# The feed-forward up projection: two copies and an accumulating transfer in place of a copy and an add

## The diff under test

ACT now copies both parts of up out of the banks: the first into `up_high`, which lies in the first 512 columns of `xn`, the second into `prod`. Both copies count `up_rest`. GpSimd waits for both and issues a transfer from `up_high` to `prod` that adds to what stands there (128 partitions of 2 KB, 256 KB in all). DVE's add goes, and `up_sum` is now counted by that transfer, 16 for each. PE waits at the head of a step for the two copies and for the sum of gate, instead of for the sum of up. DVE's `product` waits for the transfer.

```diff
+        up_high = xn[:, 0, 0:512].rearrange("p (k c) -> p k c", k=2)
@@ block.gpsimd
+            def up_added(b, l, e):
+                f = ffn_no(b, l, e)
+                for stp in range(1, FF_STEPS):
+                    pool.wait_ge(up_rest, 2 * (WIDE * f + stp))
+                    pool.dma_start(prod[:, :, :], up_high, accum_op=ALU.add).then_inc(up_sum, 16)
+
             for l in range(DEPTH):
+                up_added(0, l, 0)
...
+                up_added(0, l, 1)
+            for l in range(DEPTH):
+                for e in range(2):
+                    up_added(1, l, e)
@@ block.scalar, up_low
                     act.wait_ge(act_lo, FF_STEPS * f + step)
+                    act.activation(up_high, ps[:, G + 2:G + 4, 0:SEQ], ACT.Copy).then_inc(up_rest, 1)
                     act.activation(prod[:, :, :], ps[:, G + 2:G + 4, SEQ:2 * SEQ], ACT.Copy).then_inc(up_rest, 1)
@@ block.tensor, step_
-                    pe.wait_ge(up_sum, WIDE * f + step - 1)
+                    pe.wait_ge(up_rest, 2 * (WIDE * f + step - 1))
+                    pe.wait_ge(gate_sum, WIDE * f + step - 1)
@@ block.vector, sums and product
-                    dve.wait_ge(up_rest, WIDE * f + stp)
-                    dve.tensor_tensor(prod[:, :, :], ps[:, G + 2:G + 4, 0:SEQ], prod[:, :, :], ALU.add).then_inc(up_sum, 1)
...
-                    dve.wait_ge(up_sum, WIDE * f + stp)
+                    dve.wait_ge(up_sum, 16 * (WIDE * f + stp))
```

## The program it belongs to

```python
def swiglu(h, w_gate, w_up, w_down):
    return (jax.nn.silu(h @ w_gate) * (h @ w_up)) @ w_down

for l in range(DEPTH):
    x = x + 0.5 * swiglu(rms_norm(x, ffn1_norm[l]), ffn1_w_gate[l], ffn1_w_up[l], ffn1_w_down[l])
    x = x + hybrid_mixer(...)
    x = x + memory_cross_attention(...)
    x = x + 0.5 * swiglu(rms_norm(x, ffn2_norm[l]), ffn2_w_gate[l], ffn2_w_up[l], ffn2_w_down[l])
return rms_norm(x, final_norm)
```

## Baseline

| What | Value |
|---|---|
| Median of 2 runs | 2333.55 us (2333.45 to 2333.64) |
| Span of the profiled execution | 2332.8 us |
| PE busy | 2318.1 us, 99% |
| DVE busy | 1550.0 us, 66% |
| ACT busy | 1194.5 us, 51% |
| POOL busy | 17.6 us, 1% |
| Mean granted TensorE clock | 0.999 |
| HBM traffic over the span | 183 GB/s, DMA engines busy 57% |

### Its profile

How to read it: one execution, slowest core, us unless ns; L and a number is a source line. 1 busy time by engine, 2 the same in 40 slices (tenths; PEclk the granted TensorE clock), 3 DMA queues, 4 the chain that set the end, 5 groups by cost and what they waited for, 6 DMA issues and landing times.

```text
span 2332.8 us, 34527 instructions
## 1 busy us (share of the span) xinstructions
PE 2318.1 (99%) x13587; PEld 2000.9 (86%) x13587; DVE 1550.0 (66%) x1454; ACT 1194.5 (51%) x1207; POOL 17.6 (1%) x15
## 2 busy tenths in 40 slices
PE   9999999999999999999999999999999999999999
PEld 8888889888888898888888888888888888888887
DVE  6667866666666677666667666476667667467666
ACT  5446456544544565655445445655445445565444
POOL 0000010000000001000000000000000000000000
PEclk9999999999999999999999999999999999999999
DMA  8656544555556564536556565546565556555653
GB/s 297 195 188 179 158 145 154 179 191 191 187 190 197 174 186 148 177 129 216 191 180 228 187 195 191 162 149 209 192 192 188 188 193 194 180 163 170 200 188 118
DMA packets 330987, 428.02 MB, mean 183 GB/s; under 512 B 17608, under 2 KB 296400, under 8 KB 330640
## 3 DMA queue, kind: packets, MB, share of 16 engines
q1 hardware_dynamic: 324832, 412.73, 55.3%
q10 hardware_dynamic: 6064, 13.98, 1.7%
HBM read 425.61 MB, written 1.05 MB: 183 GB/s over the span
## 4 chain that ended last, share of the span: by engine, by line
PE 97%; DVE 2%; ACT 1%; DMA 0%; issue 0%; ACTq 0%; DVEq 0%
PE ps L1144 25%; PE ps L1030 18%; PE ps L1031 18%; PE ps L1032 18%; PE ps L1148 13%; PE ps L1043 1%; PE ps L1343 0%; DVE wlo L1710 0%; PE ps L1412 0%; PE ps L1422 0%; DMA xres<-in_x 0%; PE ps L1569 0%; PE ps L1383 0%; PE ps L1263 0%; ACT arena L888 0%
## 5 line engine op out<-in xcount | busy, mean ns | idle before, releaser
L1710 DVE TENSOR_TENSOR wlo<-raw,whi 128x2048 fp32r<-128x2048 f32 x390 | 892.9, 2291 | 495.9 <-ACT whi L518 495.4
L518 ACT ACTIVATE whi<-raw 128x2048 fp32r<-128x2048 f32 x392 | 746.6, 1906 | 592.7 <-PE ps L1032 364.7
L1144 PE MATMUL ps<-hT,whi 128*128 128x512 f32 x2560 | 610.8, 390 | 0.0
L1144 PEld LDWEIGHTS ps<-hT,whi 128*128 128x128 f32 x2560 | 474.9, 188 | 95.1
L1030 PE MATMUL ps<-whi,hT 128*128 128x512 f32 x920 | 368.7, 401 | 1.3 <-DVE hT L2232 1.1
L1032 PE MATMUL ps<-whi,hT 128*128 128x512 f32 x920 | 359.4, 391 | 0.0
L1031 PE MATMUL ps<-wlo,hT 128*128 128x512 f32 x920 | 358.7, 390 | 0.0
L1148 PEld LDWEIGHTS ps<-hT,wlo 128*128 128x128 f32 x2560 | 329.3, 191 | 13.1
L1148 PE MATMUL ps<-hT,wlo 128*128 128x256 f32 x2560 | 333.3, 283 | 0.0
L1030 PE MATMUL ps<-whi,aT_hi 128*128 128x512 f32 x640 | 250.0, 391 | 0.0
L1031 PE MATMUL ps<-wlo,aT_hi 128*128 128x512 f32 x640 | 249.9, 391 | 0.0
(11 more groups left out here) (299 smaller groups left out, 1906.0 us busy)
## 6 DMA issues: line engine op xcount, KB each, us to landing
raw<-in_w_ffn SPq DMA_DIRECT2D x264, 512.0 KB, 4.3
raw<-in_w_in SPq DMA_DIRECT2D x144, 512.0 KB, 4.8
raw<-in_ffn_w_down SPq DMA_DIRECT2D x88, 512.0 KB, 4.2
raw<-in_ffn_w_up SPq DMA_DIRECT2D x86, 512.0 KB, 4.0
raw<-in_ffn_w_gate SPq DMA_DIRECT2D x86, 512.0 KB, 4.9
raw<-in_w_out SPq DMA_DIRECT2D x32, 512.0 KB, 4.1
gain<-in_gains ACTq DMA_DIRECT2D x16, 512.0 KB
raw<-in_cross_wk SPq DMA_DIRECT2D x16, 512.0 KB, 4.4
```

The lines of the kernel that those rows point to most:

```text
L518: act.activation(whi[:, s, :, 0:cols], raw[:, s, :, 0:cols], ACT.Copy).then_inc(hi_ready, 1)
L1144: pe.matmul(ps[:, G + n, :], whi[:, s, k, n * P:(n + 1) * P], both[k], start=first and k == 0, stop=False, skip_group_check=True)
L1710: dve.tensor_tensor(wlo[:, s, :, 0:cols], raw[:, s, :, 0:cols], whi[:, s, :, 0:cols].bitcast(F32), ALU.subtract).then_inc(lo_ready, 1)
```

## Timing with the edit

Slower: a run takes 1.2% more time than it did.

| What | Before | After |
|---|---|---|
| Median of 2 runs, us | 2333.55 (2333.45 to 2333.64) | 2361.02 (2360.51 to 2361.52) |
| Ratio to before | | 1.0118, 95% interval 1.0088 to 1.0147 |
| Span of the profiled execution, us | 2332.8 | 2358.7 |
| PE busy, us | 2318.1 | 2326.4 |
| DVE busy, us | 1550.0 | 1508.7 |

The changed kernel is 1.2% slower, 27.5 us by the medians and 25.9 us by the profiled spans. The medians are the better measure of the change: in every execution of the kernel before that has both numbers on record, the time is 1.8 to 2.1 us above the span, so the profiled span of 2332.8 belongs to an execution of about 2334.8 us, and those at the median have spans near 2331.4. The 0.75 us that stood around the span were the distance between two different executions. The forecast was 2364.3 us.

What follows compares the result with a forecast made beforehand. PE, busy 99% of the span, was taken as the bound. Seven block ends at 4.8 - 0.73 and the last at 4.1 - 1.88 gave 30.7 us, on 2332.8 plus 0.75 around the span 2364.3 us; range 2343 to 2386.

Steps and rivals of the forecast that it cites:

- The parts that cost nothing: DVE's 80 adds removed, PE's earlier release at a step's head, and ACT's 80 more copies: 0 us each.
- The transfer in the loop: 72 loop steps: cost 0, covered by PE's pair of wide units as long as T stays within 11.3 us.
- T: Time from the end of ACT's second copy until DVE can start `product`; the prediction is wrong outside 2 to 7 us.
- The transfer in step 10: Last step of the 8 blocks, covered only by the previous down unit: 28.5 + 2.2 = 30.7 us.
- T - 1.88: PE's wait before the last down unit; in the last block, with no next stage, the whole cost, 2.2 us.
- T - 0.73: Cost of each of the other 7 block ends, in two waits, the second 1.15 us; 28.5 us in all.
- The price T: Adding transfer counted as 512 KB: 4.8 us at the 7 passages, 4.1 us in the last block.
- The Trainium skill's price: Fixed 2.0 us and 436 GB/s: 2.6 us for 256 KB, 13.8 us for the whole; prices neither addition nor company.
- The clock: Rival: TensorE's clock falls in the new gaps before the last down unit, 4.4 us more, 2369; about even odds.
- Hidden: Rival: the transfer at block ends lands by T = 0.73 and costs nothing, 2333 to 2335 us; chance 0.03.
- faster: Rival: PE's earlier release at a step's head wins time, at most all 14.7 us without a matmul, 2319; chance 0.01.
- slower by more than 2%: Rival, a long transfer at block ends: T from 6.7 us; T = 8 gives 57 us, 2391; chance 0.20.

Runs made afterwards that it cites:

- doubled transfer: Transfers in the 72 loop steps only, DVE adding in step 10; one plain copy, waited for, ahead of each adding transfer: 2367.49 us, ratio 1.0146.
- fourfold one: Transfers in the 72 loop steps only, DVE adding in step 10; three plain copies ahead of each adding transfer: 2700.85 us (one run).

## Review

### Why the prediction was right, point by point

- *The parts that cost nothing.* Right. DVE's add gone, the second copy, PE's earlier release: behind the start the lag did not move between the block ends by more than 0.05 us, and the kernel with the change in the loop alone has a ratio of 1.0001.
- *The transfer in the loop.* Right in its cost, and the limit of 11.3 us for T was confirmed to some 0.15 us by the doubled transfer; the fourfold one is held by another chain, T + 4.62 us a step. Most of this cover was needed: T reached 9.27 us in the loop, outside the 2 to 7 us beyond which the prediction called itself wrong (it read T in step 10, where it held), and only the cover made that harmless. What I had not seen is step 9: its `product` delays DVE's sum for step 10, where there is little slack, and its limit is 8.4 us. With T at 4.0 to 4.7 in step 9 this did not matter.
- *The transfer in step 10.* Right. The last block cost 1.68 where T - 1.88 is 1.71. The four ends without a fall of the clock, of blocks 1, 3, 5 and 7, cost 3.29, 3.32, 3.25 and 3.49, where T - 0.73 is 3.26, 3.30, 3.24 and 3.47. The passage has a loss behind the first wait, and taking DVE's late split away left T - 1.88. But it does not show as forecast, as 7 waits of about 1.15 us for the first split of turned pieces: at the four ends without a fall PE waits for `xn` (1.9 us in all) and for that split (1.1 us in all), at the three with a fall for neither. Nor is the sum of these waits the whole difference: with the 15.2 us for `rest` they are 18.2 of the 27.2 us; the other 9 lie in what the profile shows as PE's busy time.
- *The price T.* The mis-sized term. I took 4.8 at a passage and 4.1 in the last block; measured were 3.97 to 4.50, mean 4.18, and 3.59. I counted an addition as twice the bytes and took the weight load's time for it. The runs show a plain 256 KB copy at 2.57 us, 1.0 for the addition, and 0.3 to 0.5 for a load beside the adding transfer. With the measured T the sum is 24.2 + 1.7 = 25.9 us, not 30.7.
- *The Trainium skill's price* (DMA: Bandwidth & Descriptors, Anatomy of one DMA) of 2.6 us for such a transfer: the plain copy in the last block, 2.57 us, agrees, and the adding one, 3.59, shows what the page leaves out. The 13.8 us that it gave for the whole are 13 below the 27.2 measured.
- *The clock.* It fell at three of seven ends; I had it at about even odds and left it out of the sum. Each such end cost 0.42 to 0.44 us over T - 0.73, where 0.41 was forecast. Three times 0.4 make 1.3 us. The last block, where nothing would have hidden it, had no fall. The 1.5 us of the full price showed when the second wait was taken away. The page TensorE: Matmul & The Clock Gate of the Trainium skill (Why this matters for your kernels) warns of idle gaps between bursts of matmuls. The trace agrees that a gap can bring the fall, but the waits here, 2.5 to 2.7 us, are shorter than the gaps that the page names.
- *The sum.* 24.2 + 1.7 for T and 1.3 for the clock: 27.2 us at the block ends, where the medians have 27.5. The 3.3 us between forecast and median are T's size, 4.8 too much, less the clock's 1.3 that the sum left out, and 0.2 that nothing here explains. So the number is nearer than its terms were: two errors of opposite sign cancel in part, which is luck. The "0.75 us around the span" did no harm, because it only led back to the median.
- *The rivals.* No adding transfer at a block's end in the changed kernel had T below 3.5 or above 6. Hidden and faster are out. What would have made it slower by more than 2% is shown by the two transfers in series at the block's end: T near 7, with the clock's falls, gives 1.0246.

### What to carry to other kernels

A transfer that stands in for a short operation costs nothing as long as the engine that waits has work of its own in between, here 11 us of matmuls in the loop, and its full latency less the slack where the program leaves the loop; 8 of 80 places made the whole loss. Look for the last iteration first, and for the one before it, whose lateness the in-order engines carry on. And before work is taken from an engine, ask whether its work was ever waited for. This add was not: with it gone from the 72 loop steps the time is the same within 0.1%, so there was nothing for the change to win.

### What the runs showed of the hardware

- A plain SBUF to SBUF transfer of 128 rows of 2 KB took 2.5 to 2.6 us from the end of the producing instruction to the start of the consuming one on free DMA engines, and 3.6 to 3.7 us on the mean of seven places beside a weight load (3.4 to 4.0 one by one). One that adds took 3.6 us, and 4.0 to 4.2 on the mean.
- Whether GpSimd or ACT issued the plain one hardly mattered, in one run of each: 0.04 us alone, 0.13 beside loads. I had expected 0.7. GpSimd's instruction takes 0.54 us for a plain one and 0.86 for an adding one.
- Two such transfers in series took 10.9 us on the mean in the running loop and 7.2 at block ends, and one that adds took up to 9.27 us in the loop; what a transfer costs is a matter of where it runs.
- TensorE's clock went to 1.2 GHz for 3.41 us at some waits of 2.2 to 2.7 us and not at others of up to 2.49 us (the end of block 6 in the kernel that holds the load back at other ends). At waits of 4.3 to 5.7 us it fell at all eight places, before the wait was over, at six of them for 6.83 us; the two with 3.41 us are waits of 5.2 and 5.7 us.
- Eight small matmuls in the wait, 1.95 us of work, left the clock up at all seven passages in two kernels; without them it fell at 2 to 5 of 7 in the four kernels with one adding transfer there. This is one profiled execution of each.
